# Layer norms: where the mean is subtracted from tiles 8 to 15

**Trace summary.** One profiled execution on the slowest core, in us unless ns is written; L12 is line 12 of the kernel. 1 busy time (PEld: TensorE's weight loads), 2 busy tenths in 40 slices (PEclk: granted clock), 3 DMA queues, 4 the chain that ended last, 5 costly groups with the idle time before them and its releaser, 6 DMA issues.

```text
span 3283.5 us, 53178 instructions
## 1 busy us (share of the span) xinstructions
PE 3233.2 (98%) x21672; PEld 2856.1 (87%) x21672; DVE 2195.1 (67%) x2836; ACT 1656.8 (50%) x2130; POOL 24.5 (1%) x38
## 2 busy tenths in 40 slices
PE   9999999999999999999999999999999999999998
PEld 8888898888888888888888888888888888888887
DVE  6577767666676456676866666745675767647676
ACT  5574345555554335554555555533554456444563
POOL 0000000000000000011000000000000000000000
PEclk9999999999999999999999999999999999999999
DMA  7351145455444554534445445455444434444343
GB/s 279 144 209 67 57 167 199 183 186 197 179 183 175 186 190 183 188 121 180 164 179 196 188 183 200 154 189 194 183 171 181 177 129 161 186 175 173 129 164 119
DMA packets 47254, 563.64 MB, mean 172 GB/s; under 512 B 5072, under 2 KB 7264, under 8 KB 10720
## 3 DMA queue, kind: packets, MB, share of 16 engines
q1 hardware_dynamic: 47072, 561.06, 45.5%
HBM read 558.92 MB, written 2.12 MB: 171 GB/s over the span
## 4 chain that ended last, share of the span: by engine, by line
PE 90%; DVE 5%; ACT 3%; issue 2%; DMA 0%; SPq 0%; DVEq 0%; ACTq 0%
PE bank L863 40%; PE bank L849 21%; PE bank L968 10%; PE bank L973 5%; PE bank L1002 3%; ACT spl_r L1775 1%; PE bank L1468 1%; DVE spl_r L2513 1%; PE bank L784 1%; PE bank L788 1%; PE bank L782 1%; DVE xb L2513 1%; DVE xa L2513 1%; DVE ring L2513 1%; DVE scr L2513 0%
## 5 line engine op out<-in xcount | busy, mean ns | idle before, releaser
L2513 DVE TENSOR_TENSOR spl_r<-ring,spl_r 128x2048 fp32r<-128x2048 f32 (+2 forms) x429 | 961.1, 2242 | 490.3 <-ACT spl_r L1775 485.3
L863 PE MATMUL bank<-all_r,spl_r 128*128 128x512 f32 x4960 | 1198.3, 394 | 3.2 <-ACT spl_r L1775 3.2
L863 PEld LDWEIGHTS bank<-all_r,spl_r 128*128 128x128 f32 x4960 | 915.8, 188 | 189.8 <-issue 8.0
L1775 ACT ACTIVATE spl_r<-ring 128x2048 fp32r<-128x2048 f32 x407 | 779.3, 1915 | 596.8 <-PE bank L849 489.8
L849 PEld LDWEIGHTS bank<-all_r,spl_r 128*128 128x128 f32 x5008 | 642.1, 191 | 24.2
L849 PE MATMUL bank<-all_r,spl_r 128*128 128x256 f32 x5008 | 650.1, 283 | 0.0
L2513 DVE TENSOR_TENSOR dsp_r<-ring,dsp_r 128x1408 fp32r<-128x1408 f32 x126 | 204.7, 1625 | 206.5 <-ACT dsp_r L1775 206.3
L968 PE MATMUL bank<-scr_r,dsp_r 128*128 128x512 f32 x1386 | 338.8, 392 | 0.0
L1775 ACT ACTIVATE dsp_r<-ring 128x1408 fp32r<-128x1408 f32 x126 | 174.4, 1384 | 283.3 <-PE bank L973 283.1
L968 PEld LDWEIGHTS bank<-scr_r,dsp_r 128*128 128x128 f32 x1386 | 252.6, 189 | 47.3
L863 PE MATMUL bank<-scr_r,spl_r 128*128 128x512 f32 x1152 | 275.7, 391 | 2.9 <-ACT spl_r L1775 2.9
(11 more groups left out here) (433 smaller groups left out, 2661.7 us busy)
## 6 DMA issues: line engine op xcount, KB each, us to landing
ring<-in_up SPq DMA_DIRECT2D x88, 2048.0 KB, 7.8
ring<-in_down SPq DMA_DIRECT2D x64, 1408.0 KB, 5.9
ring<-in_ib SPq DMA_DIRECT2D x34, 2048.0 KB, 7.8
ring<-in_pg SPq DMA_DIRECT2D x16, 2048.0 KB, 7.8
ring<-in_out SPq DMA_DIRECT2D x16, 2048.0 KB, 8.0
ring<-in_in SPq DMA_DIRECT2D x12, 2048.0 KB, 7.7
ring<-in_ec SPq DMA_DIRECT2D x11, 2048.0 KB, 8.3
ring<-in_ea SPq DMA_DIRECT2D x8, 2048.0 KB, 10.7
```

What stands on the lines that cost most here:

```text
L863: mm(b[:, :], WHI[half][:, kk, :], pair(name, kk), start=kk == 0, stop=False, skip_group_check=True)
L1775: A(high[half], w[:, :, half * P:(half + 1) * P], ACT.Copy).then_inc(S["w_hi"], count)
L2513: return V.tensor_tensor(out, a, b, op)
```

**Starting point.**

- time, median of 3 runs: 3286.09 us (3285.43 to 3287.58)
- the profiled execution: its own time: 3285.26 us
- the profiled execution: span: 3283.5 us
- PE busy: 3233.2 us, 98%
- PEld busy: 2856.1 us, 87%
- DVE busy: 2195.1 us, 67%
- ACT busy: 1656.8 us, 50%
- POOL busy: 24.5 us, 1%, 38 instructions
- chain that ended last, by engine: PE 90%, DVE 5%, ACT 3%, issue 2%

**Task.**

```python
def layer_norm(x, g, b, eps=LN_EPS):
    mu = jnp.mean(xf, -1, keepdims=True)
    var = jnp.mean(jnp.square(xf - mu), -1, keepdims=True)
    return ((xf - mu) * lax.rsqrt(var + eps) * g + b).astype(x.dtype)

for layer in range(DEPTH):                      # DEPTH = 2
    ...                                         # y = mixer(x) @ w_out
    x = layer_norm(DN_ALPHA * x + y, ln1_g[layer], ln1_b[layer])
    x = layer_norm(DN_ALPHA * x + conv_ffn(x, ...), ln2_g[layer], ln2_b[layer])
    x = x + jax.nn.sigmoid(x @ ple_w_gate[layer]) * (p[layer] @ ple_w_proj[layer])
```

**Change tried.** For tiles 8 to 15 of every layer norm the subtraction of the mean is made by GpSimd, in two instructions of four tiles, each 128 partitions by 1024 elements. They wait for `ln_var` alone. VectorE's `scaled` of these tiles waits for the new semaphore `ln_moved`. GpSimd's program has otherwise two memsets, before the first norm, and 32 additions of a bias in the mixer of the second layer, between norms 1 and 2. Nothing else differs.

```diff
@@ GpSimd's program
+            def centred(n, res):
+
+                pool.wait_ge(S["ln_var"], n + 1)
+                for first in (8, 12):
+                    tiles_ = res[:, first:first + 4, :]
+                    nc.gpsimd.tensor_tensor(tiles_, tiles_, repeat(SV, 4), ALU.subtract).then_inc(S["ln_moved"], 1)
+
+            centred(0, xbv)
+            centred(1, xbv)
+
             pool.wait_ge(S["in_bias"], 16)
             for h in range(16):
...
+            centred(2, xav)
+            centred(3, xav)
@@ VectorE's program, normed()
                 rhs(nxt, 0, 1)
-                cent(8, 12)
+                ve.wait_ge(S["ln_moved"], 2 * n + 1)
                 scaled(8, 12)
                 rhs(nxt, 1, 2)
-                cent(12, 16)
+                ve.wait_ge(S["ln_moved"], 2 * n + 2)
                 scaled(12, 16)
                 ve.wait_ge(S["ln_y"], 5 * n + 5)
```

More of the change, by code:

```diff
@@ L324, in build @@
         names = ["g_done", "mb_done", "warm", "in_vec", "in_mat", "in_x", "first_hi", "first_lo", "in_p", "in_bias", "bias_out", "out_done",
-                 "dve", "act", "setup", "x_ready", "mixed", "ln_sum", "ln_shift", "ln_add", "ln_res", "pg_sig", "out_res", "ln_cent", "ln_sq", "ln_var", "ln_log", "ln_std",
+                 "dve", "act", "setup", "x_ready", "mixed", "ln_sum", "ln_shift", "ln_add", "ln_res", "pg_sig", "out_res", "ln_cent", "ln_sq", "ln_var", "ln_moved", "ln_log", "ln_std",
                  "z_act", "z_dve", "xc_act", "xc_done", "up_act", "up_gelu", "up_h", "pg_m", "pg_act", "h_up", "lam_e",
```

**Effect.** The edit hardly moved the run time (+0.42%).

The changed kernel takes 3299.38 us (median of 6 runs, 3297.97 to 3301.48) against 3285.98 us before: 13.4 us more, a ratio of 1.0042 with a 95% interval of 1.0032 to 1.0052. The profiled execution took 3301.48 us, its span is 3299.7 us.

What follows compares the result with a forecast made beforehand. TensorE's waits around the norms were taken as the bound. Losses of 3 to 4 us in two norms and about 2 in the others gave 10 to 12, weighed down to 9: 3295 us, range 3286 to 3301.

Steps and rivals of the forecast that it cites:

- the relief: Second and fourth norm: less ScalarE waiting for VectorE, at most 1.95 us each, nothing in first and third; ceiling 3 to 4 us.
- take turns by whole instructions: GpSimd and VectorE in the norms: one waits for the other's whole instruction, as read from the bias additions.
- The estimate of 2.1 us: Each GpSimd 128x1024 subtraction: 2.1 us, 4.2 a norm, extended from smaller additions of 0.45 and some 0.69 us.
- The first and third norm: GpSimd's turns ahead of the first scaled tiles, no slack behind TensorE's start: 3 to 4 us lost in each.
- The late start: First and third norm: GpSimd's turns put up to 4.2 us ahead of TensorE's start.
- The second and fourth norm: VectorE's sequence there grows by 4.2 less 2.4, about 2 us lost in each.
- the gap that waiting for one's own write leaves: After each early VectorE subtraction, `link` leaves a short gap; the waiting GpSimd was expected to go in there.
- The milder case: VectorE keeps its turn while it has work; only second and fourth norm pay, 1.8 us each: 3290 us.
- the likeliest case: All four norms: GpSimd goes in between VectorE's early subtractions; 10 to 12 us lost in all.

**Why the prediction was right.**

The main cause of the 13.4 us: GpSimd and VectorE can't work at once on these operands, each waits for the other's whole instruction, and GpSimd's two instructions ran before VectorE had scaled its first tiles. In all four norms VectorE stood twice for about 2 us, and TensorE's start on the next product moved back by the sum, 4.1 us. Four times that is 16.4 us, against the 16.2 by which the profiled spans differ. With GpSimd's work alone put in, VectorE's work unchanged and no result shared, the kernel took 3302.2 us against 3285.7, so 16.5 us come from GpSimd's presence; with VectorE's relief alone it took 3281.4, a gain of 4.3.

- The forecast put the relief at no more than 3 to 4 us. With the relief alone 4.3 were measured (interval 1 to 7), 3.1 of them in the second and fourth norm, where ScalarE's wait for VectorE fell from 1.95 to 0.69 us. In the first and third, where none was expected, it brought 0.2 and 1.0; the 1.0 is TensorE's clock, not a wait: its matmuls took 12.24 us in place of 13.23, at 1.00 granted in place of 0.87.
- That the two engines take turns by whole instructions, read from two bias additions of GpSimd (3.20 us beside a VectorE subtraction in place of 1.14), held. The estimate of 2.1 us for GpSimd's 128x1024 was right as the time for which VectorE stands: its second subtraction of the first norm took 3.25 us in place of 1.22, so it stood for 2.03, and 2.0 to 2.2 elsewhere. As GpSimd's own time it was a little short: where GpSimd started while VectorE was idle, its instruction is recorded at 2.35 us. The Trainium skill says the same of the turns in "SBUF — State Buffer", Who interferes with whom: a VectorE instruction with two SBUF inputs contends with a GpSimd instruction that reads SBUF, and the one that comes second fully blocks until the first is done. The trace agrees, with these 2.03 us. "GPSIMD Engine Reference" of the Trainium skill, section 3.1, gives about 2.6 cycles an element at 1.2 GHz, from which I would estimate 2.2 us; the measured 2.35 decides.
- The first and third norm: 3 to 4 us each were forecast, 5.1 and 4.4 measured. The late start was as forecast, 4.1 us in both (in the first 7.51 us from the variance to the next product's first matmul before, 11.57 after). The term left out is TensorE's clock. Between its start and the first full-width matmul TensorE has almost no gap in either kernel, but it ran longer at 1.2 GHz of its 2.4: that stretch grew from 13.38 to 14.42 us in the first norm and to 13.73 in the third.
- The second and fourth norm are where the sum was mis-sized: "about 2 us each" was forecast, 3.8 and 3.4 measured. The step took VectorE's total, 4.2 us more less 2.4, as what TensorE would see. But both of GpSimd's turns fell ahead of the first scaled tiles there too, and the two subtractions saved lie behind them. In the second norm TensorE started 4.1 us later, after 6.19 us of idle time in place of 2.07. Behind that start its idle time fell from 2.25 to 0.24 us, but the lower clock took most of this back (0.76 granted in place of 1.00, 14.43 us busy for 96 matmuls in place of 12.76), so the stretch was only 0.3 us shorter, and 0.8 in the fourth.
- The reason given for who goes first, the gap that waiting for one's own write leaves, isn't what decides. In the second norm of the changed kernel itself GpSimd's second turn came behind a weight subtraction that is followed by no such wait. With GpSimd started later, two VectorE instructions that wait for nothing of VectorE's own stood for 2.2 us each. A waiting GpSimd instruction goes in after whichever instruction VectorE is in. The order of the turns came out as forecast because GpSimd waits from the variance on, and so gets in behind VectorE's first two instructions, whatever they are; to that extent the forecast was right by luck.
- The milder case, in which VectorE keeps its turn as long as it has work, was not met in any norm of any run; weighing it in is what took the sum from the 10 to 12 us that the likeliest case gave down to 9.

What bears out the place of the turns: with GpSimd waiting until tiles 4 to 7 are scaled, the kernel took 3293.3 us, though GpSimd's results come later and its work is the same. TensorE then idled 2.86 us in the first norm, as before the change. With GpSimd's work in eight instructions of one tile, each stop of VectorE is about 0.5 us, and the kernel took 3293.1. Both are still slower than the kernel before, by 7.6 and 7.3 us.

Whether the longer idle time is what lowered TensorE's clock stays open; no run kept TensorE busy during the wait. After 5.96 to 6.91 us of idle time (the changed kernel, and GpSimd's work alone put in) it began at 1.2 GHz in all eight norms. After 2.07 to 3.82 us either level is seen: with GpSimd started later, four matmuls took 0.71 us after 2.86 us of idle time in the first norm and 1.19 us after 2.85 in the third.

**What to carry to other kernels.**

Before moving work from VectorE to an idle GpSimd, look in the trace for a place where both have run at once on SBUF operands: if the records of the two grow by each other's length there, the work isn't moved but put in VectorE's way, at GpSimd's slower rate (VectorE stands 2.0 us for what it does itself in 1.2). Then ask where in VectorE's order the turn will fall. Here the two turns ahead of the first output of a stage cost their full length, 4.1 us, and TensorE then restarted at its lower clock. If such work must go to GpSimd, hold it back until the first outputs are out, or cut it into small instructions, since VectorE waits for a whole one. Each of the two nearly halved the loss here, and neither removed it; both together were not run. Price relief from the wait it removes, not from the busy time it takes away: here 9.8 us of VectorE's work were worth 4.3.

**What the runs showed of the hardware that was not expected.**

- A GpSimd instruction that is waiting gets in after the current VectorE instruction even when VectorE's next one has nothing else to wait for (3.41 us in place of 1.22, twice in a row). With GpSimd's work in eight pieces, eight VectorE instructions in a row each stood once in the second norm, 0.4 to 0.6 us apiece: the two streams alternated.
- Recorded busy time holds the waiting on both engines: GpSimd's 3.63 us a piece in the changed kernel are 2.35 where one starts beside an idle VectorE, and VectorE's busy time rose by 7.5 us while it had 9.8 us less to do.
- GpSimd's cost to VectorE was less than GpSimd's own duration: a 128x256 subtraction recorded at 0.72 us kept VectorE standing for 0.54, and a 128x1024 one, 2.35 us by itself, for 2.0 to 2.2.
- TensorE's clock at the start of a product was not the same from norm to norm after equal idle time (0.71 and 1.19 us for the same four matmuls after 2.86 and 2.85 us). In the kernel with VectorE's relief alone it made the third norm 1.0 us shorter, where TensorE had nothing to wait for.
